# Whole-block high and low parts in the expert layers of a two-block transformer kernel

### What does this kernel compute?

```python
PEER_HEADS = 8; PEER_NKEYS = 128; PEER_N = 128 * 128; PEER_TOPK = 16; D_MODEL = 1024
def peer(h, w_q, subkeys, u, v):
    def block(xb):
        q = (xb @ w_q).reshape(PEER_BLOCK, PEER_HEADS, 2, PEER_DHALF)
        s = jnp.einsum('thpd,hpkd->thpk', q, subkeys).astype(jnp.float32)
        s1, i1 = lax.top_k(s[:, :, 0], PEER_TOPK)
        s2, i2 = lax.top_k(s[:, :, 1], PEER_TOPK)
        cand = s1[..., :, None] + s2[..., None, :]   # 16 x 16 pairs
        ...
        top, pos = lax.top_k(cand, PEER_TOPK)
        idx = jnp.take_along_axis(cidx, pos, axis=-1)
        g = jax.nn.softmax(top, axis=-1)
        ue, ve = u[idx], v[idx]
        act = jax.nn.gelu(jnp.einsum('td,thkd->thk', xb, ue), approximate=False)
        return jnp.einsum('thk,thkd->td', g * act, ve)
```

### Which lines change?

In both expert layers, for every block but the first three, the high part is made by one ScalarE operation of 1024 columns and the low part by one VectorE operation of 1024 columns, in place of two of 512 each. The whole high part waits until TensorE has used the whole of the block whose buffer it takes. In the down half the split of the weighed activations, which stood between the two halves on both engines, now stands behind the whole weight block. Semaphores count up by two, so the waits of TensorE and of the transfers stay as they were.

```diff
--- before.py
+++ after.py
@@ -1428,6 +1428,12 @@
                     act.wait_ge(used, 2 * (s - RB) + half + 1)
                 high_part(nc, high[:, s % RB, cut], raw[:, s % RR, cut]).then_inc(high_ready, 1)
 
+            def make_whole_high(s):
+                act.wait_ge(loaded[s % RR], 16 * (s // RR + 1))
+                if s >= RB:
+                    act.wait_ge(used, 2 * (s - RB) + 2)
+                high_part(nc, high[:, s % RB, :], raw[:, s % RR, :]).then_inc(high_ready, 2)
+
             def evacuate(s):
                 kind, b = stream[s]
                 act.wait_ge(used, 2 * s + 2)
@@ -1528,11 +1534,9 @@
                 if s == turn_at + 1:
                     keep_picks()
                 if s + AHEAD < SLOTS:
-                    make_high(s + AHEAD, 0)
+                    make_whole_high(s + AHEAD)
                 if 0 <= s - UP + 1 < DOWN:
                     weighed_high_part(s - UP + 1)
-                if s + AHEAD < SLOTS:
-                    make_high(s + AHEAD, 1)
                 for g in range(NG):
                     if route_at[g] == s:
                         last_one_hot(g)
@@ -1549,6 +1553,10 @@
                 cut = slice(half * 512, (half + 1) * 512)
                 dve.wait_ge(high_ready, 2 * s + half + 1)
                 low_part(nc, low[:, s % RB, cut], raw[:, s % RR, cut], high[:, s % RB, cut]).then_inc(split, 1)
+
+            def make_whole_low(s):
+                dve.wait_ge(high_ready, 2 * s + 2)
+                low_part(nc, low[:, s % RB, :], raw[:, s % RR, :], high[:, s % RB, :]).then_inc(split, 2)
 
             lists = [(j, t, half) for j in range(HP) for t in range(TT) for half in range(V)]
             values = [S[:, j, t, half, :] for j, t, half in lists]
@@ -1756,11 +1764,9 @@
                 if 0 <= d < DOWN:
                     weigh(d)
                 if s + AHEAD < SLOTS:
-                    make_low(s + AHEAD, 0)
+                    make_whole_low(s + AHEAD)
                 if 0 <= d < DOWN:
                     weighed_low_part(d)
-                if s + AHEAD < SLOTS:
-                    make_low(s + AHEAD, 1)
                 if s in step_at:
                     rank_step(*step_at[s])
                 if s in finish:
```

### What does the profiler show before the change?

The page is one execution under the profiler, slowest core; times in us unless marked ns, Lnnn a source line. Parts: engine busy times, 40 slices in busy tenths (PEclk is TensorE's granted clock), DMA queues, the critical chain, the costliest instruction groups (busy, mean ns, idle before and its releaser), DMA issues. The chain is left out here.

```text
span 4303.5 us, 66217 instructions
## 1 busy us (share of the span) xinstructions
PE 3998.0 (93%) x23012; PEld 3513.8 (82%) x23012; DVE 3259.7 (76%) x7426; ACT 2075.0 (48%) x4087; POOL 576.5 (13%) x437
## 2 busy tenths in 40 slices
PE   7989999999999998989999999898897999998898
PEld 5568999999888886779998787688876878887777
DVE  7777999899688886669865777674766777657676
ACT  5434433677344443245575555444454444435544
POOL 0000034223222220004772000000000000000000
PEclk9989999999999998999999999999898999999999
DMA  6245488799999993757898888444335545434543
GB/s 241 103 142 173 159 308 302 264 303 313 373 347 352 355 346 129 257 180 215 230 239 256 281 283 271 157 184 130 123 116 175 195 165 189 156 97 129 165 186 146
DMA packets 411642, 939.81 MB, mean 218 GB/s; under 512 B 52570, under 2 KB 234058, under 8 KB 397786
## 3 DMA queue, kind: packets, MB, share of 16 engines
q1 hardware_dynamic: 356060, 801.85, 55.4%
q0 software_dynamic: 55296, 134.31, 9.7%
HBM read 842.60 MB, written 93.42 MB: 218 GB/s over the span
## 5 line engine op out<-in xcount | busy, mean ns | idle before, releaser
L181 DVE TENSOR_TENSOR w_low__2<-w_raw__2,w_high__2 128x512 fp32r<-128x512 f32 x544 | 362.1, 690 | 122.4 <-ACT w_high__2 L176 99.6
L176 ACT ACTIVATE w_high<-w_raw 128x512 fp32r<-128x512 f32 x576 | 342.9, 625 | 212.8 <-PE side L163 88.2
L181 DVE TENSOR_TENSOR w_low<-w_raw,w_high 128x512 fp32r<-128x512 f32 x576 | 383.8, 694 | 71.3 <-ACT w_high L176 70.3
L161 PE MATMUL hidden<-hT_high__2,w_high 128*128 128x384 f32 (+1 forms) x1280 | 425.5, 332 | 11.3 <-DVE w_low L181 11.3
L162 PE MATMUL hidden<-hT_low__2,w_high 128*128 128x384 f32 (+1 forms) x1280 | 421.0, 329 | 0.0
L163 PE MATMUL hidden<-hT_high__2,w_low 128*128 128x384 f32 (+1 forms) x1280 | 420.7, 329 | 0.0
L176 ACT ACTIVATE w_high__2<-w_raw__2 128x512 fp32r<-128x512 f32 x544 | 322.8, 624 | 125.3 <-DMA w_raw__2<-in_peer_v 54.1
L161 PE MATMUL hidden__3<-hT_high__4,w_high__2 128*128 128x256 f32 x1152 | 326.4, 283 | 1.1 <-ACT activated__2 L1441 1.1
L163 PE MATMUL hidden__3<-hT_high__4,w_low__2 128*128 128x256 f32 x1152 | 322.7, 280 | 0.0
L162 PE MATMUL hidden__3<-hT_low__4,w_high__2 128*128 128x256 f32 x1152 | 322.7, 280 | 0.0
L1323 POOL DMA_INDIRECT scattered_dram<-selected__3,routing_cells x128 | 246.5, 1925 | 155.6 <-DVE selected__3 L1675 93.3
(11 more groups left out here) (960 smaller groups left out, 11696.8 us busy)
## 6 DMA issues: line engine op xcount, KB each, us to landing
w_raw<-in_peer_u SPq DMA_DIRECT2D x128, 512.0 KB
w_raw<-in_peer_v SPq DMA_DIRECT2D x128, 512.0 KB
w_raw__2<-in_peer_u SPq DMA_DIRECT2D x128, 512.0 KB
w_raw__2<-in_peer_v SPq DMA_DIRECT2D x128, 512.0 KB
activated_dram<-activated SPq DMA_DIRECT2D x128, 192.0 KB
routing_dram<-routing SPq DMA_DIRECT2D x24, 1024.0 KB
routing_chunk<-routing_dram SPq DMA_DIRECT2D x16, 1536.0 KB
activated_again<-activated_dram SPq DMA_DIRECT2D x128, 192.0 KB, 5.2
```

The source lines that it names most:

```text
L161: nc.tensor.matmul(out, lhs[0], rhs[0], start=start, stop=False, skip_group_check=True)
L176: return nc.scalar.activation(high, src, ACT.Copy)
L181: return nc.vector.tensor_tensor(low, src, high.bitcast(F32), ALU.subtract)
```

### What were the times without the change?

| | |
|---|---|
| median of 3 runs | 4309.11 us (4298.53 to 4312.83) |
| profiled execution: its time, span | 4305.28 us, 4303.5 us |
| TensorE busy | 3998.0 us (93%) |
| TensorE weight load busy | 3513.8 us (82%) |
| VectorE busy | 3259.7 us (76%) |
| ScalarE busy | 2075.0 us (48%) |
| mean granted TensorE clock | 0.960 |

### What did the forecast say?

The prediction took TensorE as the limit where the change acts. From 4309 us it added 22 for the second layer's late chain and subtracted 5 for the first layer: about 4326 us, range 4300 to 4355.

### Did it help?

Change in run time: +0.78%.

The kernel is slower: the ratio to the kernel before is 1.0078 (95% interval 1.0061 to 1.0096), with medians of 4337.69 us (4331.70 to 4343.56, five runs) against 4300.18 us (4298.53 to 4312.83, five runs: the three of the table before and two more). The quotient of the two medians is 1.0087; the ratio with its interval is the better measure, and it puts the change at about 33 us (0.0078 of 4300). That is small, under one per cent, but clear of the noise. The profiled execution after took 4331.7 us, with a span of 4329.8 us.

A forecast was written before the change was run, and what follows sets the result against it.

The forecast's parts named there:

- Shorter operations save little, because TensorE is the limit.: Second layer's down half: TensorE busy 198.59 of 200 us, so fewer, longer operations on mostly waiting engines save little directly.
- The chain from the buffer's release through the high, low and weighed low parts is too long for the second layer's block.: Second layer's down half: chain 0.15 us late plus 0.2 us restart; about 0.18 us a block, 22 us over 127 blocks.
- A late start releases the buffers later, so only every second block loses.: Second layer's down half: late starts delay buffer release, so loss comes every second block, about 0.18 us a block.
- In the first layer the chain still fits.: First layer: a block takes about 4.1 us, so the chain was claimed to fit; no loss was counted there.
- VectorE's shorter time gives 5 us back in the first layer's up half.: First layer's one-hot products, which wait 8.3 us for VectorE: shorter VectorE work was claimed to give 5 us back.
- The main term: Second layer's down half: the late chain from buffer release to weighed low part, claimed to cost 22 us.
- The other way that the prediction named: Hand-offs overlap, the chain just fits, VectorE time returns fully in the first layer's up half: about 4300 us; no separate chance.

### Why the prediction held, and which of its terms failed

The change made the kernel slower by 0.78% (interval 0.61 to 0.96%). The main cause: in the second layer's down half, the whole high part of a weight block may start only when TensorE has released the whole buffer, and it stands, with the whole low part, ahead of the weighed parts that TensorE needs for its very next block. From the release to the next block there are then 1.06, 1.23 and 0.42 us of work, where there were 0.42 and 0.42. TensorE's weight load waited 108 times for the weighed low part, 47.7 us in all (6 times and 4.2 us before); some 65 of the 128 blocks, every second one, began late for it, and this half grew from 361.8 to 385.5 us. With the whole operations in the down halves alone the ratio was 1.0065 (1.0049 to 1.0080). With a fifth buffer of high and low parts in the second layer, everything else as changed, the half took 359.1 us and the ratio was 1.0009 (0.9998 to 1.0019). With two halves in the changed order it took 362.3 us, at 1.0000 (0.9987 to 1.0012). So neither that order nor the size is enough alone: it is the whole operation's wait for the whole buffer, with the short, urgent split behind it. Whole operations with the weighed split ahead of them are no way out with four buffers: that kernel took 4412.54 us, because ScalarE's splits then waited for VectorE's weighing, and the next weighing for ScalarE's whole high part, 3.13 us a block for most blocks.

- *Shorter operations save little, because TensorE is the limit.* Right. VectorE's busy time fell by 58.8 us (3259.7 to 3200.9), and none of the four halves (the up half and the down half of each layer) became shorter by more than 0.5 us. One low part of 1024 columns took 1.22 us, against an estimate of 1.23, and one high part 1.06 us, against 1.0. The Trainium skill, in "VectorE: DVE Perf Modes", section "The TRN2 errata", says that VectorE and ScalarE operations that read SBUF pay a fixed cost per instruction, and gives (N + 151) / 0.96 ns for a VectorE addition of two fp32 tensors of N columns. The trace agrees for the subtraction here, with 690 ns for 512 columns and 1223 to 1224 ns for 1024.
- *The chain from the buffer's release through the high, low and weighed low parts is too long for the second layer's block.* Right, and the size too: 22 us were forecast from 0.18 us a block, and 23.7 us came, 0.185 us for each of 128 blocks. In one turn of the trace the release came at 2504.56 us and the block behind the chain started at 2507.34, 2.78 us later; TensorE, without a stop, would have begun it 2.51 us after the release (at 2507.07, one block of 2.79 us after 2504.28). The chain was therefore 0.27 us late and the restart cost 0.11 us more; 0.15 us late and 0.2 us for hand-off and weight load had been forecast, the latter from no row; the two errors nearly cancel (0.38 us in all, against 0.35).
- *A late start releases the buffers later, so only every second block loses.* Right in the count, and the trace shows the reason: after a late start the release falls on the block's very start (both at 2507.34 us) and not 0.28 us into it, so the next chain just fits. Blocks started at 2501.38, 2504.28, 2507.34 and 2510.24 us, that is in steps of 2.90, 3.06 and 2.90 us. A pair takes 5.96 us in place of 5.58, so 0.38 us are lost in two blocks, 0.19 in one.
- *In the first layer the chain still fits.* Right for its down half: a block takes 4.1 us there, and the half grew by 2.7 us only (530.4 to 533.1); between 1130 and 1640 us its weight load waited once for the weighed low part before and twice after. With the whole operations in the down halves alone it took 535.0 us.
- *VectorE's shorter time gives 5 us back in the first layer's up half.* Wrong; this term had the wrong sign. The waits for the one-hot tiles, from which the 5 us were taken, were 8.3 us before and 8.3 us after, and the up half grew from 787.4 to 793.8 us. With the whole operations in the up halves alone the kernel was slower too, 1.0017 (1.0004 to 1.0031), with 793.1 us; with them in the down halves alone the up half was back at 786.6 us. The four kernels with whole operations in that half took 789.6 to 794.4 us and showed four stops of TensorE each for ScalarE's copies of routing tiles, 5.8 to 9.9 us in all; the three with halves took 786.6 to 789.4 us, with one or two such stops of 3.5 to 3.7 us. The two groups nearly touch (789.4 and 789.6), and why these copies came later was not tested: ScalarE's own wait for the stores that free the routing tiles' buffers was 48.3 us before and 55.0 us after, and ScalarE's longer operation, VectorE's later start and the timing of the stores all remain possible.

As a change, 17 us were forecast (22 less 5) and about 33 us came by the ratio, nearly twice as much; the four halves of the trace add up to 32.3 us (23.7, 6.4, 2.7 and -0.5). The main term came true, and where 5 us were subtracted for the first layer's up half, 6.4 should have been added. That the forecast of 4326 us lies only 12 us below the median of 4337.69 us is in part luck: it started from 4309.11 us, the median of the first three runs of the kernel before, and with two more that median is 4300.18 us. The other way that the prediction named, in which the hand-offs overlap and the chain just fits, did not occur.

The Trainium skill, in "Perfetto Trace Analysis", section "Optimization Strategy", says that one and the same gap that keeps returning on the engine that should be saturated can mean too few buffers for the next tile. The run with the fifth buffer agrees: 108 waits of the weight load for the weighed low part became 2.

### What carries over to other kernels?

Before two operations are joined, ask what the first of them was allowed to start on: half a buffer released early is slack, and a joined operation gives it up. Then ask what stands behind the joined operation in its engine's order, and follow the sum from release to use against the time of one block; here 0.28 us from a block's start to the release, then 1.06, 1.23 and 0.42 us for the whole high, the whole low and the weighed low part, make 2.99 us, more than a block of 2.79 us. Time saved on an engine that waits is no gain, and a spare buffer may be what makes a joined operation free: here a fifth one took the loss of the second layer's down half back, though not the small one of the first layer's up half.

### What did the runs show of the hardware that was not expected?

A stop of TensorE costs something in the block after it too. The weight load began 0.06 us after the weighed low part ended (2507.28 to 2507.34), but the first matmul behind a stop is recorded with 0.50 us in place of 0.39, and the second starts 0.34 us after it (2507.34, 2507.68) in place of 0.23. This makes the step of 2.90 us that follows a stop 0.11 us longer than an undisturbed block, although at its end the next block's first matmul follows at the usual distance. Two operations in a row on VectorE overlap a little in the records: the weighed low part started at 2506.86, when the low part ahead of it was still recorded until 2506.95.
